# An encoder block with pooling and neighbourhood attention on eight cores: K products of two key blocks together, one semaphore for each load, first weights converted by engines

**Profile.** One profiled execution on the slowest core, in us unless ns is written; L12 is line 12 of the kernel. 1 busy time (PEld: TensorE's weight loads), 2 busy tenths in 40 slices (PEclk: granted clock), 3 DMA queues, 4 the chain that ended last, 5 costly groups with the idle time before them and its releaser, 6 DMA issues.

```text
span 1937.8 us, 39300 instructions; the slowest of 8 cores (1923.1 to 1937.8 us)
## 1 busy us (share of the span) xinstructions
PE 1723.8 (89%) x13967; PEld 901.7 (47%) x14216; DVE 987.1 (51%) x1889; ACT 829.5 (43%) x1227; POOL 94.0 (5%) x163
## 2 busy tenths in 40 slices
PE   1799886999998996997789996899999999999998
PEld 1344442444454553554455554544444444444443
DVE  2244422443355662564456674655565655565554
ACT  2255563332255763565556675233323332232332
POOL 2001011111000000000000000000000000000000
PEclk9899997999999997998999999999999999999999
DMA  9966566543544564454643336744332344233421
GB/s 188 223 200 226 193 174 196 196 153 142 165 126 117 147 165 131 110 138 126 159 108 103 115 92 186 239 165 158 102 130 105 138 158 158 91 122 104 158 87 55
DMA packets 117421, 283.44 MB, mean 146 GB/s; under 512 B 11438, under 2 KB 39854, under 8 KB 108654
## 3 DMA queue, kind: packets, MB, share of 16 engines
q1 hardware_dynamic: 69726, 173.20, 28.4%
q0 software_dynamic: 38576, 84.64, 15.8%
q10 hardware_dynamic: 8928, 23.07, 4.0%
HBM read 205.91 MB, written 100.90 MB: 158 GB/s over the span
## 4 chain that ended last, share of the span: by engine, by line
PE 71%; DMA 13%; ACT 5%; issue 5%; SPq 2%; DVE 2%; ACTq 0%; POOL 0%; DVEq 0%; POOLq 0%
PE bankpair L420 17%; PE bankpair L362 8%; PE bankpair L389 8%; PE bankpair L823 8%; PE bankpair L570 7%; PE bankpair L598 6%; PE bankpair L842 5%; DMA sb_VP<-v_s 4%; PE bankpair L917 4%; PE bankpair L948 3%; DMA sb_Wv<-w_in 2%; DMA u_s<-sb_Us 2%; DMA sb_VC<-v_s 2%; ACT sb_PT L923 2%; DMA sb_Wq<-w_in 1%
## 5 line engine op out<-in xcount | busy, mean ns | idle before, releaser
L923 ACT ACTIVATE sb_PT<-bankpair 128x1024 bf16<-128x1024 f32 (+1 forms) x368 | 335.4, 924 | 231.4 <-PE bankpair L917 156.6
L420 PE MATMUL bankpair<-sb_Wo,sb_MIX 128*128 128x512 bf16 x1506 | 331.9, 379 | 1.6
L929 DVE TENSOR_TENSOR sb_PT<-sb_PT,sb_FT 128x1024 bf16<-128x1024 bf16 (+1 forms) x264 | 175.8, 666 | 175.1 <-ACT sb_PT L923 173.6
L842 PE MATMUL bankpair<-sb_Wz,sb_HT 128*128 128x512 bf16 x696 | 195.5, 397 | 62.1 <-ACT sb_Us L214 50.9
L420 PEld LDWEIGHTS bankpair<-sb_Wo,sb_MIX 128*128 128x128 bf16 x1536 | 149.8, 98 | 178.4
L598 PE MATMUL bankpair<-sb_Wv,sb_HT 128*128 128x512 bf16 x798 | 185.7, 382 | 17.3 <-DMA sb_Wv<-w_in 16.4
L570 PE MATMUL bankpair<-sb_HT,sb_Wk 128*128 128x512 bf16 (+1 forms) x809 | 191.3, 388 | 1.2
L823 PE MATMUL bankpair<-sb_HT,sb_Wq 128*128 128x512 bf16 x712 | 182.6, 380 | 9.2 <-issue 5.7
L389 PE MATMUL bankpair<-sb_HT,sb_Wg 128*128 128x512 bf16 x744 | 178.2, 379 | 1.3
L362 PE MATMUL bankpair<-sb_HT,sb_Wg 128*128 128x512 bf16 x744 | 176.3, 379 | 1.4 <-issue 0.2
L426 ACT ACTIVATE sb_junk<-sb_Y 128x1024 bf16<-128x1024 f32 x48 | 50.8, 1058 | 265.3 <-DVE sb_Y L423 265.3
(11 more groups left out here) (87 smaller groups left out, 1763.3 us busy)
## 6 DMA issues: line engine op xcount, KB each, us to landing
sb_X<-xall SPq DMA_DIRECT2D x51, 512.0 KB, 4.9
sb_HT<-hT_s SPq DMA_DIRECT2D x24, 1024.0 KB, 6.1
sb_XR<-xall SPq DMA_DIRECT2D x48, 512.0 KB, 9.0
y<-sb_O POOLq DMA_DIRECT2D x48, 512.0 KB, 3.7
sb_UW<-u_s SPq DMA_DIRECT2D x58, 256.0 KB, 4.0
sb_KR<-kT_s SPq DMA_DIRECT2D x14, 1024.0 KB, 7.4
kT_s<-sb_KTs POOLq DMA_DIRECT2D x13, 1024.0 KB, 4.2
v_s<-sb_Vs POOLq DMA_DIRECT2D x49, 260.0 KB, 2.7
```

The costliest lines, as they stand in the source:

```text
L420: S.op('tensor', lambda e, po=po, kc=kc, cg=cg, j=j: e.matmul(banks[po][:, :], MIX[:, kc, j * 128:(j + 1) * 128], Wo[kc // 4][:, kc % 4, c ...
L842: S.op('tensor', lambda e: e.matmul(banks[pb][:, :], src[:, kc, j * 128:(j + 1) * 128], Wz[:, kc, cg * 512:(cg + 1) * 512], start=(kc == 0 ...
L923: S.op('scalar', lambda e: e.activation(out=PT[ps][0:nk, bi, :, 0:n].rearrange('p (a b) q -> p a b q', a=2), in_=bank2[sp][0:nk, :].rearra ...
L929: S.op('vector', lambda e: e.tensor_tensor(out=PT[ps][0:nk, bi, :, 0:n], in0=PT[ps][0:nk, bi, :, 0:n], in1=bl['E'](hs), op=ALU.mult), read ...
```

**Timings so far.**

| | before |
|---|---|
| time, median of 3 runs | 1940.35 us (1939.93 to 1942.94) |
| time of the profiled execution | 1939.34 us |
| its span on the slowest core | 1937.8 us (cores 1923.1 to 1937.8) |
| TensorE matmul busy | 1723.8 us, 89% |
| VectorE busy | 987.1 us, 51% |
| ScalarE busy | 829.5 us, 43% |
| mean granted TensorE clock, dies 0 and 1 | 0.967, 0.969 |

**Reference program.**

```python
h = rms_norm(x, norm_g)
u, g_pool, q, k, v, g_na = split(h @ w_in)          # six groups of 1,024 columns
# pooling mixer: mean over windows of 2, 4, 8, 16 tokens minus the token, then a 256x256 map per group
pooled = (win_sum / count - u)
pool_out = einsum('blgc,gcd->blgd', pooled, w_pool) * pool_scale * silu(g_pool)
# neighbourhood attention: 16 heads of 64; tokens form a grid 64 wide; each query sees 8 x 16 neighbours and the meta tokens
s_grid = (q_r . k_neighbours) * scale + rpb_bias
s_meta = (q_r . k_meta) * scale + meta_bias
p = softmax(concat([s_meta, s_grid]))
na_out = (p_m @ v_m + p_g @ v_neighbours) * silu(g_na)
y = rms_norm(x + concat([pool_out, na_out]) @ w_out, final_g)
```

**Modification.**

- Semaphores: the two halves of each V pair and V combination, the windows of u, the meta keys and values and the constants each get a semaphore of their own; a DMA issued by GpSimd never shares one with another queue's.
- First weights: the K and V weights are loaded by SyncE as float32 into eight staging buffers of 256 columns each, which lie where later tables go, and converted by ScalarE and VectorE in turn; before, GpSimd's DMA converted them. Four come after the first chunk's activations, four after the second's. K of chunks 0 and 1 is made before V of chunk 0.
- Query weights: the transposed value weights come in four parts in the third round, into a buffer of their own name at the same place, and the fold follows one round later; the four query weight loads have a name and a semaphore each and go two by two at later places.
- Tables: the exponentials of the bias tables are issued after the K products and ahead of V, not behind V.
- Attention: blocks are taken two by two, also across units. The K products of both are issued, then the filling, stores and V products of both. The meta scores of a tile are made in the last two blocks of the tile before.
- The first weights and the first chunk of stage 3 are loaded by GpSimd's queue.

```diff
         if o.is_dma:
+            dma = (dma, eng == 'gpsimd')
             if dma not in self.dsem:
                 self.dsem[dma] = [self.es.enter_context(self.nc.semaphore('d_' + re.sub('[^0-9a-zA-Z]+', '_', str(dma)))), 0]
...
+        with ExitStack() as es:
+            stage = [('WS%d' % i, [128, KC, 256], F32) for i in range(8)]
+            alloc(es, [v + (8192 * ((i + 4) % 8),) for i, v in sorted(enumerate(stage), key=lambda v: (v[0] + 4) % 8)], 0, -1)
+        with ExitStack() as es:
+            alloc(es, [('WuT', W1, BF16)], 0, 0)
...
-            def p3_load(ci):
+            def p3_load(ci, q='sync'):
                 s0, sn, t0, nt = p3chunks[ci]
...
-                S.op('sync', lambda e, cs=cs, t0=t0, nt=nt, N=N: e.dma_start(out=HT3[cs][:, :, 0:N], in_=hT_d[t0 // 4]),
+                S.op(q, lambda e, cs=cs, t0=t0, nt=nt, N=N: e.dma_start(out=HT3[cs][:, :, 0:N], in_=hT_d[t0 // 4]),
...
-                             writes=[('UW', cs, k), ('UW', cs, k, 'a')], dma=('UW', cs))
-                S.op('sync', lambda e, cs=cs, t0=t0, nt=nt: e.dma_start(
+                             writes=[('UW', cs, k), ('UW', cs, k, 'a')], dma=('UW', cs, k))
...
-                        S.op('sync', lambda e, cb=cb: e.dma_start(out=Wg[cb][:], in_=wg_s[:, :, cb * 256:(cb + 1) * 256]),
+                        S.op('gpsimd', lambda e, cb=cb: e.dma_start(out=Wg[cb][:], in_=wg_s[:, :, cb * 256:(cb + 1) * 256]),
...
-                        S.op('sync', lambda e, cb=cb - 8: e.dma_start(out=Wo[cb][:], in_=wo_s[:, cb * 4:(cb + 1) * 4, :]),
+                        S.op('gpsimd', lambda e, cb=cb - 8: e.dma_start(out=Wo[cb][:], in_=wo_s[:, cb * 4:(cb + 1) * 4, :]),
...
-                def p1_weights(xdeps):
-                    for cb in range(4):
-                        S.op('gpsimd', lambda e, cb=cb: e.dma_start(out=Wk[:, :, cb * 256:(cb + 1) * 256],
-                                                                   in_=w_in_v[:, :, 3072 + cb * 256:3072 + (cb + 1) * 256]),
-                             reads=(xdeps if cb == 0 else []), writes=[('Wk', cb)], dma=('wk', cb))
-                    for cb in range(2):
-                        S.op('gpsimd', lambda e, cb=cb: e.dma_start(out=Wv[:, :, cb * 512:(cb + 1) * 512],
-                                                                   in_=w_in_v[:, :, 4096 + cb * 512:4096 + (cb + 1) * 512]),
-                             writes=[('Wv', cb)], dma=('wv', cb))
+                def p1_weight(i):
+
+                    WS, W, c0 = T['WS%d' % i], (Wk if i < 4 else Wv), (3072 if i < 4 else 4096) + i % 4 * 256
+                    S.op('sync', lambda e: e.dma_start(out=WS[:], in_=w_in_v[:, :, c0:c0 + 256]), writes=[('WS', i)], dma=('WS', i))
+
+                def p1_wcast(i):
+                    WS, W = T['WS%d' % i], (Wk if i < 4 else Wv)
+                    evac('vector' if i % 2 else 'scalar', lambda: W[:, :, i % 4 * 256:i % 4 * 256 + 256], lambda: WS[:],
+                         [('WS', i)], [('Wk' if i < 4 else 'Wv', i % 4)])
+
+                def p1_consts():
                     S.op('gpsimd', lambda e: e.dma_start(out=bandw[:], in_=bandw_d), writes=['bandw'], dma='c7')
...
-                    S.op('gpsimd', lambda e: e.dma_start(out=Wq[:], in_=wuT_v), writes=['Wq'], dma='wut')
...
-                                    banks[pb][:, gg * 256:(gg + 1) * 256], Wq[:, uc, dk * 128:(dk + 1) * 128], Wp[:, uc, :],
+                                    banks[pb][:, gg * 256:(gg + 1) * 256], WuT[:, uc, dk * 128:(dk + 1) * 128], Wp[:, uc, :],
                                     start=(k == 0), stop=(k == 1)),
-                                     reads=['Wq', 'Wp'], writes=[PS(pb)])
+                                     reads=[('WuT', uc // 2), 'Wp'], writes=[PS(pb)])
...
-                                 reads=[('HT', hs), ('Wv', cg)], writes=[PS(pb)])
+                                 reads=[('HT', hs), ('Wv', 2 * cg), ('Wv', 2 * cg + 1)], writes=[PS(pb)])
...
-                for j in range(chunks[0][1]):
+                tiles = [(ci, j) for ci in order for j in range(chunks[ci][1])]
+                after = dict(zip(tiles, tiles[1:]))
+                for j in range(4):
                     p1_load(0, j)
-                p1_weights([('X', tile_xs[(0, j)]) for j in range(chunks[0][1])])
-                for j in range(chunks[0][1]):
+                for i in range(4):
+                    p1_weight(i)
+                for j in range(4):
                     p1_front(0, j)
                     p1_T(0, j)
                     p1_HTevac(0, j)
+                for j in range(4):
+                    p1_load(1, j)
+                for i in range(4, 8):
+                    p1_weight(i)
+                p1_consts()
+                p1_keep(0)
+                for j in range(4):
+                    p1_wcast(j)
+                    p1_K(0, [2 * j, 2 * j + 1])
+                for j in range(4):
+                    p1_front(1, j)
+                    p1_T(1, j)
+                    p1_HTevac(1, j)
+                    p1_wcast(4 + j)
+                p1_keep(1)
+                for j in range(4):
+                    p1_K(1, [2 * j, 2 * j + 1])
...
+                    p1_VU(0, j)
                 tpi = 0
                 p1_tload(0); p1_tload(1)
-                tiles = [(ci, j) for ci in order for j in range(chunks[ci][1])]
-                after = dict(zip(tiles, tiles[1:]))
-                p1_front(order[1], 0)
                 for idx, ci in enumerate(order):
+                    if idx == 0:
+                        continue
                     ntc = chunks[ci][1]
                     nxt = order[idx + 1] if idx + 1 < len(order) else None
                     ntn = chunks[nxt][1] if nxt is not None else 0
-                    p1_keep(ci)
+                    if idx > 1:
+                        p1_keep(ci)
                     for j in range(4):
                         if j < ntn:
                             p1_T(nxt, j)
                             if (nxt, j) in after:
                                 p1_front(*after[(nxt, j)])
-                        p1_K(ci, [2 * j, 2 * j + 1])
+                        if idx > 1:
+                            p1_K(ci, [2 * j, 2 * j + 1])
+                        if idx >= 2 and j % 2 == 1 and tpi < len(pieces):
+                            p1_table(tpi); p1_table(tpi + 1)
+                            tpi += 2
+                            if tpi < len(pieces):
+                                p1_tload(tpi); p1_tload(tpi + 1)
                         if j < ntn:
                             p1_HTevac(nxt, j)
                         if j < ntc:
                             p1_VU(ci, j)
-                        if ci in (3, 4):
-                            p1_fold(4 * (ci - 3) + j)
-                        if idx >= 1 and j % 2 == 1 and tpi < len(pieces):
-                            p1_table(tpi); p1_table(tpi + 1)
-                            tpi += 2
-                            if tpi < len(pieces):
-                                p1_tload(tpi); p1_tload(tpi + 1)
-                    if ci == 5:
-                        for cb in range(4):
+                        if idx in (4, 5):
+                            p1_fold(4 * (idx - 4) + j)
+                        if idx == 2:
+                            S.op('gpsimd', lambda e, j=j: e.dma_start(out=WuT[:, 2 * j:2 * j + 2, :], in_=wuT_v[:, 2 * j:2 * j + 2, :]),
+                                 writes=[('WuT', j)], dma=('wut', j))
+                        if idx in (8, 10) and j < 2:
+                            cb = idx - 8 + j
                             S.op('gpsimd', lambda e, cb=cb: e.dma_start(out=Wq[:, :, cb * 256:(cb + 1) * 256],
                                                                        in_=w_in_v[:, :, 2048 + cb * 256:2048 + (cb + 1) * 256]),
-                                 writes=['Wq'], dma='wq')
+                                 writes=[('Wq', cb)], dma=('wq', cb))
...
                             for c in range(2):
-                                v_cell(VP[i % 2][q], 64 * c, i, 2 * q + 1 + c, ('VP', i % 2, q, c), ('VP', i % 2, q))
+                                v_cell(VP[i % 2][q], 64 * c, i, 2 * q + 1 + c, ('VP', i % 2, q, c), ('VP', i % 2, q, c))
...
                     for hh, i in enumerate(tl['ch']):
-                        v_cell(VC[w], 64 * hh, i, 7 * w, ('VC', w, hh), ('VC', w))
...
-                         reads=['km_d'], writes=[('KM', par)], dma='c5')
...
-                         reads=[('HT2_', ci % 2), 'Wq'], writes=[PS(pb)])
+                         reads=[('HT2_', ci % 2), ('Wq', fc // 2)], writes=[PS(pb)])
...
-                fill = []
-                left = 0
-                for ui, u in enumerate(units):
-                    t, s, G = u
+                run = dict(fill=[], left=0)
+
+                def unit_begin(ui):
+                    t, s, G = units[ui]
                     tl = TILES[t]
```

(157 more changed lines are left out.)

**Predicted.** The prediction took TensorE, busy 1,724 of 1,938 us, as the bound. It summed 20 (start) + 28 (query weights) + 78 (attention) + 12 (transition) = 138 us, took 135, and forecast 1,805 us, range 1,770 to 1,855.

**After the run.** Run time went down by 7.2%.

| | before | after |
|---|---|---|
| time, median of 4 runs each | 1941.2 us | 1802.35 us (1800.71 to 1803.88) |
| ratio, 95% interval | | 0.9284 (0.9268 to 0.9300) |
| profiled execution, its span | 1939.34, 1937.8 us | 1800.71, 1799.1 us |
| stage 1: start to the first Q matmul | 493.3 us | 441.2 us |
| attention: from there to the first gate matmul | 730.3 us | 642.1 us |

The kernel became 139 us faster, 7.2%. The two marks are the starts of the first Q matmul (L823 before, L864 after) and of the first gate matmul (L362, L368) in the two traces: stage 1 gave 52 us, attention with the transition 88 us, and the last stage took 1.6 us more.

The account below looks back on a forecast made before the run.

Parts of the forecast that it names:

- the V semaphores: Attention: SyncE's 149 us wait on V pair loads delays a store and so TensorE; 60 us back, 10 from the clock.
- the start: First 64 us: K products of two chunks fit before V can begin at about 67 us; net about 20 us won.
- the query weights: 250 to 350 us: K and V stores stand behind four loads sharing a semaphore; own semaphores and later places win 28 us.
- the tables: Stage 1: tables moved ahead of V give a few us, not counted in the sum.
- the pairs: Attention: blocks taken two by two make half as many switches into the K products; 8 us back.
- The feared loss: Attention: 184 pairs each wait 1.6 us for two exponentials, 290 us lost, time about 2,095 us; doubted, slower given 0.04.
- The 90 us that TensorE was read to idle: Attention before the change: TensorE idles 90 of 700 us at 0.96 of the clock.
- Transition to the gates: Between attention and gates: TensorE idles 16 us behind a late attention store; 12 us back.

**Why the prediction was right, and where its terms were not.**

The forecast was 1,805 us (1,770 to 1,855), and 1,802 us were measured: the total and the main cause were right. That the total came within 3 us is luck: the V semaphores, the start and the query weights were put 16, 10 and 5 us too high, the tables and the pairs 24 and 13 us too low.

- **Main cause: the semaphores of the V loads.** The prediction said that SyncE waits for the first half of a V pair to land before it issues the second, that a store behind it comes late, and that the copy waiting for that store holds TensorE, 60 us and 10 more from the clock. Two changed lines alone, a semaphore for each half, took the kernel from 1,941 us to a ratio of 0.9721, 54 us, all in attention; putting the shared semaphores back into the changed kernel cost 75 us. SyncE's waits for V loads, 149 us for pairs and 77 us for combinations, are gone. With the two lines alone TensorE's wait for the copy fell from 51.0 to 16.3 us. Right in mechanism and near in size.
- **Pairs of blocks**, put at 8 us for half as many switches into the K products: one block at a time costs 21 us. The reason held and the term was mis-sized. A V product starts 29 ns after the V product before it, but a K product 126 ns after a V product (medians, with single blocks), and the pairs go into the K products half as often; from start to start the K products take 10 us less and the V products 13 us less. The Trainium skill, "TensorEngine Tiling (Array Packing)", section "Key Properties", says that changing the tiling mode drains TensorE; the 0.1 us more at a change from V products on 128 rows to K products on 64 agrees in direction with it. The feared loss, waits for both exponentials, was 8.6 us and not 290. The 90 us that TensorE was read to idle in 700 us of attention were too many: some 16 of them stand where that core's trace lacks records of matmuls, and core 1, whose trace has them, idled 68 us.
- **Transition to the gates**, 12 us for the late attention store: the one wait of 15.7 us there is under 1 us after. It stood (13.4 us) when only the V semaphores were changed, so it does not come from them, and with the V semaphores put back into the changed kernel no wait there was over 3.3 us; in the trace before, the store stands behind loads of weights on SyncE, which the change gives to GpSimd. That this is the cause was not tried alone.
- **Query weights**, 28 us by own semaphores and later places: the size was near, the first half of the reason failed. Own semaphores alone gave 4 us; the later places alone, with the shared semaphore, gave 23 us. It is not the issue that holds the halo stores but the loads' data ahead of them in the same queue: issued 19 us earlier, they landed up to 22.9 us after issue.
- **Start**, 20 us: mis-sized. The first K product of the third chunk, when both traces have all of K and V of two chunks behind them, came at 120.7 us before and 110.5 us after, 10 us. The step that failed is that the K products of both chunks fit ahead of about 67 us, when the loads would let V begin: the last V weights had landed by 61.3 us and were converted by 66.4 us, but TensorE had then just begun the K products of the second chunk and reached V only at 80.7 us, since it waited 2.4 to 3.5 us for the normalised activations of each of that chunk's four tiles, with ScalarE and VectorE also converting weights in between.
- **Tables ahead of V**, "a few us that I don't count": 24 us alone (stage 1 is 19 us shorter). TensorE idled 15 us from 64 to 250 us before, which the sum put at nothing; 13 of them went with the tables' new place alone, and the clock there rose from 0.97 to 0.99. Each group of two exponentials brings two table loads of 1.28 us with it, so when they stood ahead of the square sum of a later tile it began 4.0 us later (103.03 to 107.04 us), and its root was held another 1.28 us. The Trainium skill, "ScalarE: Activation LUTs", section "What ACT_TABLE_LOAD costs", gives about 1,283 ns for such a load; the trace agrees with 1.28 us.

The parts account for the whole. In the mean over the eight cores of the profiled executions stage 1 became 54.5 us shorter; the later query weights alone shorten it by 22.9 us, the tables alone by 21.3, and the start, by the traces, gives 10. Attention with the transition became 84.3 us shorter; the V semaphores alone shorten it by 51.2 us, the pairs are worth 20.6, and the transition, by the traces, some 15. The start and the transition were not tried alone.

**What to carry to other kernels.**

A wait for a DMA by a count that several DMAs share is a wait for all of them: where the two loads into the halves of a buffer use one semaphore and each must wait for the older load into its half, the second is issued only when the first has landed, and everything behind it in that queue comes late, even a store that has nothing to do with them. Look for an issuing queue that waits on DMAs, and follow the queue to the engine that idles. Short idle that waits for nothing the profile shows can be a missing record: compare the counts with another core's. For a large load that isn't urgent the place counts for more than the semaphore, since stores in the same queue land behind it; and work of an engine that stands ahead of the next tile's first step belongs where that engine otherwise waits.

**What the runs showed of the hardware.**

- Two blocks' K products, 16 matmuls of 64 rows by 128 columns, hold TensorE less than twice as long as one block's 8: in the kernel after, the next matmul began 0.56 us after 16 of them (at 614.64 us) and 0.33 us after 8 in the kernel before (at 1003.38 us). So the second 8 cost 0.23 us. What a change to them costs shows at its start too: a K product began 126 ns after a V product and 312 ns after a filling matmul of 512 columns, where the next V product began after 29 ns and the next filling matmul after 216 ns (medians of the kernel before, core 1).
- Stores of 260 KB in GpSimd's queue landed 2.4 to 6.8 us after their issue with at most one load of query weights still under way ahead of them, and up to 22.9 us after it behind four such converting loads (4 MB of float32) in the same queue.
- A stall of TensorE can cost more than itself: right after the 22.6 us wait 16 K products of 384 columns took 4.7 us where they took 2.8 us shortly before, and the granted clock of that 100 us stretch was 0.85.
